# A streaming-encoder layer on eight cores: the modulation vectors moved from VectorE to TensorE's column tiles, with new load orders and an fp32 last chunk

## The diff under test

The layout of `w_ada` and `w_in` in memory is rearranged on the host so that each partition's run is 8 KB (4 KB before). TensorE forms the modulation vectors: for each piece of 1 MB four fp32 matmuls of 128x512, each with a stationary operand of 32 columns of which one holds the activation of `c`, go to four column tiles of the array (`tile_position=(0, q)`), and ScalarE copies the sum bank (`keep_mod`). Vector 1 has a buffer of its own (`ring2`, in the space of `wo`). The loads run in a new order: vectors 0 and 1, `w_in`, `w_out`, vectors 2, 3, 4, gate/up chunks 0 and 1, vector 5, then the rest with the down weights of chunk j-2 behind gate/up of chunk j. The down product of chunk j runs one chunk later, gate2 is formed at chunk 0 and spread at chunks 3 and 4, and the last chunk is computed in plain fp32 from the raw weights, its down weights in two loads. The output stage reads the PSUM banks directly.

```diff
-        B_COL = {0: (1, 1), 1: (5, 5), 3: (1, 1), 4: (5, 6)}
+        B_ADA = (2, 4, 1, 1, 4, 1)
+        B_COL = {0: 1, 1: 5, 3: 5, 4: 7}
...
+        def ring_of(v):
+
+            return (ring2, ring_in[1], 16) if v == 1 else (ring, ring_in[0], 16 * max(v, 1))
+
+        LAST = NCH - 1
+        GATE_AT = (3, 4)
...
-            def load_ada(v, first=0, end=PIECES):
-
-                mm = ADA[v]
-                for i in range(first, end):
-                    rows = w_ada[2 * i * P:2 * (i + 1) * P, mm * D:(mm + 1) * D].rearrange("(k p) n -> p k n", p=P)
-
-                    if i < PIECES - 1:
-                        for h in range(NH if v else 0):
-                            sp.wait_ge(fold_done[h], (v - 1) * KT + 2 * (i + 1))
-                        sp.dma_start(ring[:, i], rows).then_inc(ring_in[i], 16)
-                        continue
-                    for h in range(NH):
-                        if v:
-                            sp.wait_ge(fold_done[h], v * KT)
-                        sp.dma_start(ring[:, i, :, half(h)], rows[:, :, half(h)]).then_inc(tail_in[h], 16)
+            def load_ada(v):
+
+                buf, landed, _ = ring_of(v)
+                before_it = 0 if v == 2 else v - 1
+                for i in range(PIECES):
+                    if v >= 2:
+                        sp.wait_ge(ada_ps, before_it * PIECES + i + 1)
+                    sp.dma_start(buf[:, i], w_ada[v, i]).then_inc(landed[i], 16)
 
             sp.dma_start(col[:, :], cols).then_inc(cols_in, 16)
             sp.dma_start(x_sb[:, :], x).then_inc(x_in, 16)
             sp.dma_start(before[:, :], x_before).then_inc(x_before_in, 16)
             load_ada(0)
             load_ada(1)
-            for j in range(NB):
-                sp.dma_start(win[:, j], w_in[j]).then_inc(win_in[j], 16)
-
-                if j % 2 and j // 2 < PIECES:
-                    load_ada(2, j // 2, j // 2 + 1)
+            for j in range(NB // 2):
+                sp.dma_start(win[:, 2 * j:2 * j + 2], w_in[j]).then_inc(win_in[j], 16)
             sp.dma_start(wpl[:, :, :], w_pool).then_inc(pool_in, 16)
+
+            sp.wait_ge(ada_ps, 2 * PIECES)
+            for i in (2, 3, 0, 1):
+                sp.dma_start(wo[:, 2 * i:2 * i + 2, :], w_out[:, 2 * i:2 * i + 2, :]).then_inc(wo_in[i], 16)
+            load_ada(2)
             load_ada(3)
-            sp.dma_start(wo[:, KT // 2:, :], w_out[:, KT // 2:, :]).then_inc(wo_pool_in, 16)
-            for n in range(NH):
-                load_ada(4, n, n + 1)
-                sp.dma_start(wo[:, 0:KT // 2, half(n)], w_out[:, 0:KT // 2, half(n)]).then_inc(wo_attn_in[n], 16)
-            load_ada(4, NH)
-            for j in range(NCH):
+            load_ada(4)
+
+            def load_gu(j):
                 s = j % SLOTS
                 if j == 0:
 
+                    sp.wait_ge(p_ps, 2)
...
+            def load_d(j):
+                s = j % SLOTS
                 if j >= SLOTS:
                     sp.wait_ge(down_ps, j - SLOTS + 1)
-                sp.dma_start(d_raw[s][:, :, :], w_d[j]).then_inc(d_in[s], 16)
+                if j < LAST:
+                    sp.dma_start(d_raw[s][:, :, :], w_d[j]).then_inc(d_in[s], 16)
+                    return
+                for f in range(2):
+                    sp.dma_start(d_raw[s][:, f, :], w_d[j][:, f, :]).then_inc(last_d_in[f], 16)
+
+            load_gu(0)
+            load_gu(1)
             load_ada(5)
+            for j in range(2, NCH):
+                load_gu(j)
+                load_d(j - 2)
+            load_d(NCH - 2)
+            load_d(LAST)
...
+            def keep_mod(v):
+
+                a.wait_ge(ada_ps, (v + 1) * PIECES)
+                if v >= 2 and ADA[v - 2] in GATES:
+                    a.wait_ge(half_ps, NH * (GATES.index(ADA[v - 2]) + 1))
+                elif v >= 2:
+                    a.wait_ge(mod_ps, COLUMNS.index(ADA[v - 2]) + 1)
+                a.activation(mod_sb[:, v % 2, :], bank(B_ADA[v]), ACT.Copy).then_inc(mod_kept, 1)
...
+            def gate_rows(g, n):
+                a.wait_ge(half_ps, NH * g + n + 1)
+                a.activation(gbc[:, half(n)], bank(B_ROWS[g][n]), ACT.Copy).then_inc(half_done, 1)
+
+            keep_mod(2)
+            for n in range(NH):
+                gate_rows(0, n)
...
+                dst = act_f[:, :, :] if j == LAST else act_hi[:, j % 2]
+                a.activation(dst.rearrange("p f t -> p (f t)"), bank(B_AT[j % 2])[:, 0:FC], ACT.Copy).then_inc(acthi_done, 1)
 
             gu_high(0, 1)
             for j in range(NCH):
-                if j + 1 < NCH:
+                if j + 1 < LAST:
                     gu_high(j + 1, 0)
+                gate(j)
+                if j + 1 < LAST:
                     gu_high(j + 1, 1)
-                d_high(j)
-                gate(j)
+                if j == 1:
+                    keep_mod(5)
+                if j in GATE_AT:
+                    gate_rows(1, GATE_AT.index(j))
                 act_high(j)
-
-            for n in range(NH):
-                a.wait_ge(last_ps, n + 1)
-                a.activation(ffn_sb[:, half(n)], bank(B_DOWN[n]), ACT.Copy).then_inc(ffn_kept, 1)
+                if 1 <= j:
+                    d_high(j - 1)
...
-            folds(0)
-            for h in range(NH):
-                last_folds(0, h)
-            folds(1)
-            for h in range(NH):
-                last_folds(1, h)
             scale_columns(0, a1, C_SC1, C_N1)
-
-            for h in reversed(range(NH)):
-                shift_columns(1, sh1, C_SH1, h)
-
-            v_.wait_ge(mod_done, 1 + NH)
+            shift_columns(1, sh1, C_SH1)
...
             for j in range(NCH):
-                if j + 1 < NCH:
+                if j + 1 < LAST:
                     gu_low(j + 1, 0)
+                gated(j)
+                if j + 1 < LAST:
                     gu_low(j + 1, 1)
-                else:
-
-                    folds(5, 1, 2)
-                gated(j)
-                if j + 2 == NCH:
-                    folds(5, 0, 1)
-                elif j + 1 == NCH:
-                    folds(5, 2, 4)
-                    fold(5, 4, 0)
-                act_low(j)
-            fold(5, 4, 1)
-            folds(5, 5)
-
+                if j < LAST:
+                    act_low(j)
+
+            v_.wait_ge(half_done, 2 * NH)
             for n in range(NH):
...
+                link(v_.tensor_tensor(gated_out[:, n, :], bank(B_DOWN[n]), gbc[:, half(n)], ALU.mult))
+                v_.tensor_tensor(x_sb[:, half(n)], x_sb[:, half(n)], gated_out[:, n, :], ALU.add).then_inc(out_done, 1)
...
+            def ada_piece(v, i):
+
+                buf, in_, landed = ring_of(v)
+                pe.wait_ge(in_[i], landed)
+                for n in range(NH):
+                    for k in range(2):
+                        q = 32 * (2 * n + k)
+                        last = pe.matmul(bank(B_ADA[v])[q:q + 32, :], cvec[:, 2 * i + k, :], buf[:, i, k, half(n)], start=i == 0,
+                                         stop=i == PIECES - 1, tile_position=(0, q))
+                last.then_inc(ada_ps, 1)
+
             def sum_columns(v):
 
-                for k in range(KT):
-                    if k % (KT // NH) == 0:
-
-                        pe.wait_ge(fold_done[k // (KT // NH)], (v + 1) * KT)
-                    last = pe.matmul(bank(B_COL[v][k // (KT // NH)])[:, k:k + 1], acc[:, v % 2, k * P:(k + 1) * P], ones[:, 0:1],
+                pe.wait_ge(mod_kept, v + 1)
+                for k in range(KT // NH):
+                    last = pe.matmul(bank(B_COL[v])[:, NH * k:NH * (k + 1)], mod_sb[:, v % 2, k * P:(k + 1) * P], heads2[:, :],
                                      start=True, stop=True)
-                    if k % (KT // NH) == KT // NH - 1:
-                        last.then_inc(mod_ps, 1)
-
-            def bias_rows(g):
-
-                for n in range(NH):
-                    pe.matmul(bank(B_ROWS[g][n]), ones[0:1, :], grow[:, g, half(n)], start=True, stop=False)
-
-            def sum_rows(v, g):
-
-                for n in range(NH):
-                    pe.wait_ge(fold_done[n], (v + 1) * KT)
-                    pe.matmul(bank(B_ROWS[g][n]), ones[:, :], acc[:, v % 2, half(n)], start=False, stop=True
-                              ).then_inc(half_ps, 1)
+                last.then_inc(mod_ps, 1)
+
+            def sum_rows(v, g, n):
+
+                pe.matmul(bank(B_ROWS[g][n]), ones[32 * g:32 * g + 1, :], grow[32 * g:32 * g + 1, half(n)], start=True, stop=False)
+                pe.matmul(bank(B_ROWS[g][n]), wide2[:, n, :], mod_sb[:, v % 2, :], start=False, stop=True).then_inc(half_ps, 1)
...
+            for i in range(PIECES):
+                ada_piece(0, i)
             sum_columns(0)
+            pe.wait_ge(rel_done, 1)
+            for i in range(PIECES):
+                ada_piece(1, i)
...
+            pe.wait_ge(mod_done, 2)
+            ada_piece(2, 0)
+            ada_piece(2, 1)
...
+            ada_piece(2, 2)
```

(124 more changed lines are left out.)

86 lines of the change are left out of this document (32 added, 54 removed).

## The computation

```python
c_act = jax.nn.silu(c)
mod = c_act @ w_ada + b_ada
shift1, scale1, gate1, shift2, scale2, gate2 = split(mod, 6)

h = rmsnorm(x, norm1_gain) * (1.0 + scale1) + shift1
q, k, v, p = split(h @ w_in)
attn_out = sliding_window_attention(q, k, v, ...)     # window 128, sinks, QK-norm, T5 bias
pool_out = multiscale_pool(p, w_pool, pool_scale)     # windows 2/4/8/16
merged = concat(rmsnorm(attn_out), rmsnorm(pool_out))
x = x + gate1 * (merged @ w_out)

h2 = rmsnorm(x, norm2_gain) * (1.0 + scale2) + shift2
ffn = (silu(h2 @ w_gate) * (h2 @ w_up)) @ w_down
x = x + gate2 * ffn
```

## The kernel as it stood

| | before |
|---|---|
| measured time, median of 3 | 247.15 us (247.09 to 247.45) |
| span of the profiled execution | 245.6 us (cores 237.7 to 245.6) |
| PE, DVE, ACT, POOL busy | 186.7 (76%), 158.6 (65%), 95.1 (39%), 90.9 us (37%) |
| moved by DMA | 71.76 MB, mean 292 GB/s |
| chain that ended last, by engine | PE 34%, DMA 33%, DVE 15%, issue 8%, ACT 5% |
| modulation folds on DVE (L557, L553) | 66.8 and 7.4 us busy |

### One profiled run, no edit

One profiled execution on the slowest core, in us unless ns is written; L12 is line 12 of the kernel. 1 busy time (PEld: TensorE's weight loads), 2 busy tenths in 40 slices (PEclk: granted clock), 3 DMA queues, 4 the chain that ended last, 5 costly groups with the idle time before them and its releaser, 6 DMA issues.

```text
span 245.6 us, 2744 instructions; the slowest of 8 cores (237.7 to 245.6 us)
## 1 busy us (share of the span) xinstructions
PE 186.7 (76%) x802; PEld 141.8 (58%) x802; DVE 158.6 (65%) x208; ACT 95.1 (39%) x122; POOL 90.9 (37%) x55
## 2 busy tenths in 40 slices
PE   0474205996959889557559999999999999995692
PEld 0043205995959354124557887877877877773270
DVE  1168386832628798286579277577568569569964
ACT  2610000101000770211549669658657667570010
POOL 0100000000080634720460845965874764659100
PEclk9999999999788999967556999999999999999659
DMA  5999999999999999999995759899999999999002
GB/s 128 319 337 241 334 311 323 301 336 312 362 315 327 307 289 332 297 347 332 342 354 231 286 188 391 272 323 352 328 320 344 348 339 339 341 318 305 31 4 85
DMA packets 17707, 71.76 MB, mean 292 GB/s; under 512 B 1594, under 2 KB 2778, under 8 KB 13339
## 3 DMA queue, kind: packets, MB, share of 16 engines
q1 hardware_dynamic: 16352, 70.83, 87.1%
q10 hardware_dynamic: 1340, 0.76, 1.2%
HBM read 70.66 MB, written 0.92 MB: 291 GB/s over the span
## 4 chain that ended last, share of the span: by engine, by line
PE 34%; DMA 33%; DVE 15%; issue 8%; ACT 5%; POOL 2%; SPq 2%; DVEq 0%; ACTq 0%; POOLq 0%
DMA ring<-w_ada 16%; DMA win<-w_in 9%; PE ps L912 8%; DMA wo<-w_out 8%; PE ps L914 7%; PE ps L913 7%; DVE gu_lo L698 6%; ACT gu_hi L422 4%; DVE acc L557 3%; PE ps L897 3%; PE ps L810 3%; PE ps L757 2%; POOL rsqk L475 1%; DVE h2f L684 1%; PE ps L936 1%
## 5 line engine op out<-in xcount | busy, mean ns | idle before, releaser
L557 DVE SCALAR_TENSOR_TENSOR acc<-ring,cact,acc 128x512 f32<-128x512 f32 x84 | 66.8, 845 | 21.6 <-DMA ring<-w_ada 20.4
L528 POOL TENSOR_TENSOR d_lo<-d_raw,d_hi 128x1024 fp32r<-128x1024 f32 x22 | 63.3, 2899 | 38.2 <-ACT d_hi L434 38.2
L698 DVE TENSOR_TENSOR gu_lo<-gu_raw,gu_hi 128x2048 fp32r<-128x2048 f32 x21 | 53.9, 2602 | 14.0 <-ACT gu_hi L422 14.0
L422 ACT ACTIVATE gu_hi<-gu_raw 128x2048 fp32r<-128x2048 f32 x22 | 41.3, 1909 | 4.0 <-DMA gu_raw<-w_gu 4.0
L912 PE MATMUL ps<-gu_hi,h_hi 128*128 128x512 f32 x88 | 37.2, 423 | 4.5 <-DVE h_lo L691 2.6
L914 PE MATMUL ps<-gu_hi,h_lo 128*128 128x512 f32 x88 | 35.5, 403 | 0.0
L913 PE MATMUL ps<-gu_lo,h_hi 128*128 128x512 f32 x88 | 35.4, 403 | 0.0
L749 PE MATMUL ps<-ones,acc 128*128 128x1 f32 x64 | 12.5, 323 | 15.7 <-DVE acc L557 15.7
L912 PEld LDWEIGHTS ps<-gu_hi,h_hi 128*128 128x128 f32 x88 | 17.2, 195 | 10.7 <-issue 7.6
L749 PEld LDWEIGHTS ps<-ones,acc 128*128 128x128 f32 x64 | 12.5, 296 | 16.6 <-issue 16.6
L434 ACT ACTIVATE d_hi<-d_raw 128x2048 fp32r<-128x2048 f32 x11 | 20.9, 1904 | 0.0
(11 more groups left out here) (148 smaller groups left out, 242.9 us busy)
## 6 DMA issues: line engine op xcount, KB each, us to landing
gu_raw<-w_gu SPq DMA_DIRECT2D x22, 1024.0 KB, 13.0
ring<-w_ada SPq DMA_DIRECT2D x18, 1024.0 KB, 16.0
d_raw<-w_d SPq DMA_DIRECT2D x11, 1024.0 KB, 9.4
ring<-w_ada SPq DMA_DIRECT2D x12, 512.0 KB, 17.8
win<-w_in SPq DMA_DIRECT2D x10, 512.0 KB, 18.5
wo<-w_out SPq DMA_DIRECT2D x1, 2048.0 KB, 21.9
wo<-w_out SPq DMA_DIRECT2D x2, 1024.0 KB, 19.2
x_sb<-x SPq DMA_DIRECT2D x1, 512.0 KB, 5.9
```

Of the source, the lines that this page charges most:

```text
L422: a.activation(gu_hi[s][:, ks, :], gu_raw[s][:, ks, :], ACT.Copy).then_inc(guhi_done, 1)
L528: g_.tensor_tensor(d_lo[s][:, f, :], d_raw[s][:, f, :], d_hi[s][:, f, :].bitcast(F32), ALU.subtract).then_inc(dlo_done, 1)
L557: ins = v_.scalar_tensor_tensor(out=a, in0=w, scalar=cact[:, 2, k:k + 1], in1=a, op0=ALU.mult, op1=ALU.add)
L698: v_.tensor_tensor(gu_lo[s][:, ks, :], gu_raw[s][:, ks, :], gu_hi[s][:, ks, :].bitcast(F32), ALU.subtract).then_inc(gulo_done, 1)
```

## On the chip

The edit cost 42.4% of the run time.

The changed kernel took 352.61 us (median of 4, 351.07 to 354.01) against 247.12 us (247.05 to 247.45) on the same chip: ratio 1.424, 95% interval 1.418 to 1.429. It is 105 us slower, far outside the range of 221 to 239 us.

What follows compares the result with a forecast made beforehand. The weight stream was taken as the bound, with TensorE nearly full in the FFN. 118 + 90 + 4 + 11 + 5 = 228 us, or stream 210 plus 10 and 8; forecast 229 us, range 221 to 239.

Steps and rivals of the forecast that it cites:

- The sum: Whole kernel: 118 + 90 + 4 + 11 + 5 = 228 us, FFN start, ten chunks, vector 5, last chunk, output.
- ten chunks at 9.0 us: FFN: ten chunks keep about 9.0 us each, 90 us, read from three chunks of the kernel before.
- nearly full (26.07 of 26.9 us): FFN before the change: three chunks took 26.9 us with TensorE busy for 26.07.
- The projections were placed 12 to 15 us earlier: Before attention: folds leave VectorE and w_in lands without vector 2 between, 9 MB less of a wait, 12 to 15 us.
- The stop of the stream: Vectors 3 and 4 wait for the ring until TensorE passes the pool product; some 10 us lost near 72 to 84.
- The FFN was to start at 118 us: FFN start: about 118 us instead of 127.3, after the earlier projections and the stopped loads.
- The 26 us behind the landing of vector 5: Kernel end before: vector 5 landed at about 219.8 us with 26 us of work behind it, the largest removal.
- the 8 us of the forecast: Kernel end after: four fp32 products of 0.9 us, two short vector steps and the store behind the last loads, about 8 us.
- the column tiles run side by side: Vector products on TensorE: four column tiles run together, so vector 5 costs four pieces of 0.9 us.
- The case that was to make the kernel slower: Vector products: tiles run one after the other, 3.6 us a piece at full clock, about 256 us; slower had chance 0.06.
- the rate of the stream where it ran: Weight stream: 316 GB/s in the projection and 341 in the FFN before; 71.8 MB at 341 GB/s are 210 us.

Runs made afterwards that it cites:

- the kernel with both moves: Changed kernel with the down weights' high part made ahead of the gate, and vector copies ahead of the bias store wait: 291.54 us, ratio 1.153.

## Afterwards

### Why the prediction was wrong

**The main cause: an order on ScalarE that closed a loop in every FFN chunk.** The sum took ten chunks at 9.0 us, as before the change. The ten took 11.8 to 20.5 us each, 15.4 on average, and 63 us more in sum. The diff moved the high part of the down weights behind the high part of the activation, which waits for TensorE's transposes; GpSimd's low parts (6.7 us) start only then, TensorE waits for them before the down product, and the next gate/up half and transposes stand behind that. Before, the high part stood ahead of ScalarE's gate step, so these 8.6 us (1.9 and 6.7) ran beside TensorE's work and the down product waited for nothing. With only that instruction put ahead of the gate step again, the down product still one chunk late, chunks of 15.3 and 15.5 us became 8.8 and 9.1 and the whole fell from 352.61 to 308.48 us, from 1.424 to 1.217 times the kernel before: 44 us by the times, 51 by the ratios, of the 105. The step that failed is the one that carried a period over to another order of the same instructions. The single instructions took about what they had taken before; TensorE was even given as nearly full (26.07 of 26.9 us), which made the period look like a limit that nothing else could exceed. The printed diff had the moved line in it.

**The projections were placed 12 to 15 us earlier; they came 15 us later.** K started at 58.9 us against 43.4. ScalarE had the copy of vector 1 (summed by TensorE at 36.6 us, copied at 55.2) behind its wait for a 384 KB store of the bias table, which had no row in the sum; the printed diff leaves these calls out. With the copies ahead of that wait K started at 40.5 us and the time fell to 339.82 us, 1.339 times the kernel before: 13 us by the times, 21 by the ratios. So the step failed on the in-order queue of one engine. It was also oversized: without that wait K started only 2.9 us earlier than before the change and the first product for the pool 4.9 us earlier.

**The stop of the stream was named, and undersized.** It was put at some 10 us near 72 to 84 us. The trace has 2 GB/s from 79 to 102 us and nothing until 109, when TensorE took the first pieces of vector 2: 30 us. Taking vector 2 ahead of the output projection gave back 3 to 5 us. Vectors 2 to 4 go through one 4 MB ring that is emptied by TensorE in its own order, and the FFN's loads stand behind them in the same queue. Before, the loads of chunks 0 to 2 were issued at 96 to 115 us, ahead of the FFN's start at 127; after, chunks 0 and 1 are issued at 144 us for a start at 163, with the 4 MB of vector 5 behind them.

**The FFN was to start at 118 us and started at 163.3.** The output projection ended at 118.4 us, 4.8 us later than before the change: its second half no longer waited 5.9 us for `w_out`, and so part of the late K was made up. The other 31 of the 36 us came behind it. From the end of the output projection to the FFN it was 13.6 us before and 44.9 after. In this stretch gate1 is formed (until 128.5 us) and a piece of vector 4, held back by the ring, lands at 152.7. The prediction's 118 us had no term for forming gate1 behind the output projection. Gate2's copies, placed on ScalarE in front of the next chunk's work, were not in the sum at all; one chunk later they gave back 4 to 5 us.

**The end.** The 26 us behind the landing of vector 5 were to shrink to 8. The 26 us were a misreading: 219.8 us is where the first piece of vector 5 landed. The last two, before the change:

```profile
L257 SPq DMA_DIRECT2D ring<-w_ada x2: 413/1960/3507, 208.6 to 209.2; - x2
DMA to landing us min/median/max: 19.0/19.4/19.7
```

They landed at about 228 us, with 17 us of work behind them, so some 9 us could be won and not 18. The last four products, the two vector steps and the store took the 8 us of the forecast (341.3 to 349.4 us), but the last load landed at 323.5 us, 26 us ahead of the end, since the same loop holds the last down chunks too; with the loop opened it was 16 us. From the last gated product to the end it took 22.9 us against 17.2 before, and 13.3 with the loop opened: the end became 4 us shorter once the loop did not hide it.

**Right: the column tiles run side by side.** The case that was to make the kernel slower, tiles one after the other, did not occur; slower came by another way. Two pieces of four 128x512 fp32 products each, in the kernel after, at a granted clock of 1.00:

```profile
109.01 1.92 PE L730 MATMUL ps<-ring,cvec 128*32 128x512 f32 x16
```

1.92 us for eight products is 0.96 us a piece, where eight full-width products of the output projection took 7.1 us, 0.89 us each. The Trainium skill, TensorEngine Tiling (Array Packing), Key Properties, says that different tiles can load and multiply in parallel; the trace agrees, with 0.96 us for four. Right was also the rate of the stream where it ran: 333 GB/s at 25 to 59 us.

**Left open.** With four moves together (the high part of the down weights first, the wait for the store last, vector 2 ahead of the output projection, gate2's copies one chunk later) the kernel is still 1.110 times the one before, 28 us on the same chip. In its trace the FFN starts 19 us later than before the change (146.3 against 127.3) and its ten intervals take 107.3 us against 90.8, while the end is 4 us shorter. The output projection ends at 106.3 us there, 7 us earlier than before, so the late start lies wholly behind it: 40 us up to the FFN against 13.6. Gate1, still formed behind the output projection, and the landing of vector 4 (at 135.7 us) are in these 40 us, and the first chunk interval (18.0 us) holds waits of 7.3 and 4.6 us for weights; the shares were not separated, and forming gate1 ahead of the output projection was not tried. Putting vector 5 behind chunk 2 did not help (2 us slower). The 8 KB runs and the fp32 last chunk were not tried alone.

### What to carry to other kernels

When a diff moves an instruction on an in-order engine, write down what it now waits for and what waits for it, once round the loop, before any duration is carried over: here one 1.9 us instruction moved behind a wait cost 44 to 51 us, with every engine idle for a quarter of a chunk or more. A wait in a queue costs all that stands behind it, so the wait for a small store belongs behind the copies that the main path needs. Work taken off one engine and given to another also moves the moment at which buffers come free: ask who empties a ring, and what else that engine has to do first. And when a landing is read from a chain, ask whether it is the first or the last piece of what is loaded.

### What the runs showed that was not expected

The 384 KB store of the bias table took 19.1 us before the change (from 11.4 us to the loads that wait for it at 30.5), 27.2 us after it, and 31.2 us in the kernel with both moves, where it was issued at 11.8 us as before, but with vectors 0 and 1 and all of w_in in the main queue; its four 64 KB loads took 9.3 us (median) before and 14.6 after. Small transfers became slower while the runs of the big ones doubled and more of them stood queued; which of the two does it was not tried. The Trainium skill, DMA: Bandwidth & Descriptors, Queues, rings and completion order, says that each DMA engine takes turns between the queues, a packet at a time; by that rule a small transfer waits its turn behind a big packet each time, which would fit the longer times.

TensorE's granted clock was lower in the closed loop: 0.78 and 0.89 over two chunks, against 1.00 in the chunks of before. In the second of them TensorE waited 2.2 us and then 2.7 us for the low parts of the down weights. The six products right behind the second wait still followed each other at 0.23 us; the eight after them, of the gate/up half, did so at 0.43 us, at the lower of the clock's two levels (1.2 GHz and not 2.4), which made the chunk about 1.5 us longer. With the loop opened the chunks of 8.8 and 9.1 us had 1.00 again.
